# S5's inputs and outputs stored by tap, and the bonus sums moved into the first chunk of a fused decoder trunk

## The diff under test

`UIN` is stored by tap: all tokens at position 0 of their block, then position 1, and so on. TensorE's S5 products then read rows of 132 adjacent elements, and so does the skip step. The two VectorE operations that fill `UIN` (out of PSUM, in token order) write through a permuted view, in two halves each, and the two last products of S5's GLU write back to token order. The bonus sums leave the stretch ahead of the chunks: bonus 0 stands between chunk 0's first products and its transposes, and bonus 1 to 5 stand behind the five levels of chunk 0; VectorE's multiplication stands ahead of each level's masks. They use banks 6 and 7, so chunk 0's first `removed` step, which writes there, moves behind the levels.

```diff
-        UIN4 = UIN[:, :, :].rearrange("p s (b l) -> p s l b", l=S5_L)
+        UIN4 = UIN[:, :, :].rearrange("p s (l b) -> p s l b", l=S5_L)
...
-                pe.wait_ge(S("s5_ucp"), 2)
-                for m in range(PAIRS):
-                    pe.wait_ge(S("rk"), m + 1)
-                    if some(m - 1):
-                        pe.wait_ge(S("bonus"), m - 1)
+                def bonus(m):
+
+                    if m == 0:
+                        pe.wait_ge(S("rk"), PAIRS)
+                    else:
+                        pe.wait_ge(S("bonus"), m)
                     for h in range(2):
-                        x = mm(BK[:, 4 + 2 * (m % 2) + h, 0:HT], BONES[:, :], SIG[:, m, h * HT:h * HT + HT])
+                        x = mm(BK[:, 6 + h, 0:HT], BONES[:, :], SIG[:, m, h * HT:h * HT + HT])
                     x.then_inc(S("bonus_mm"), 1)
...
+                            pe.wait_ge(S("bonus"), PAIRS)
...
                 pe.wait_ge(S("tilde"), 1)
-                pe.wait_ge(S("bonus"), PAIRS)
                 for p in range(PAIRS):
                     products(0, p)
+                bonus(0)
...
                                 for q in range(G3):
-                                    removed_pair(c, 0, q)
+                                    if c:
+                                        removed_pair(c, 0, q)
...
                             corrected(c, n, g, n == levels - 1)
-                    for g in range(1 if not short else 0, 2):
+                        if c == 0:
+                            bonus(n + 1)
+                    for g in range(1 if c and not short else 0, 2):
...
                     if u >= 20:
-                        scaled("in0", UIN[:, u - 20:u - 19, :], n, slot)
+                        by_tap = lambda ap: ap.rearrange("p (b l) -> p b l", l=S5_L)
+                        ve.wait_ge(S("w_used"), n + 1)
+                        for h in range(2):
+                            o = UIN4[:, u - 20, :, S5_NB // 2 * h:S5_NB // 2 * (h + 1)].rearrange("p l b -> p b l")
+                            x = tt(o, by_tap(BK[:, 2 * slot + h, 0:HT]), by_tap(RSTI[:, h, 0:HT]), ALU.mult)
+                        x.then_inc(S("ps_free"), 1)
                         return
...
-                for m in range(PAIRS):
+                def bonus(m):
+
                     ve.wait_ge(S("bonus_mm"), m + 1)
-                    tt(halves(SIG[:, m, 0:T]), bk(4 + 2 * (m % 2), 2), halves(RKV[:, 2 * PAIRS + m, 0:T]), ALU.mult)\
+                    tt(halves(SIG[:, m, 0:T]), bk(6, 2), halves(RKV[:, 2 * PAIRS + m, 0:T]), ALU.mult)\
                         .then_inc(S("bonus"), 1)
...
                     for n in range(levels):
+                        if c == 0:
+                            bonus(n)
...
+                    if c == 0:
+                        bonus(PAIRS - 1)
...
-                    u = UIN[:, t, :].rearrange("p (b a l) -> p a l b", a=2, l=2)
                     for b in range(2):
-                        x = stt(u[:, b], u[:, b], PRM[:, PC_SD + t:PC_SD + t + 1],
-                                BK[:, 4 - 4 * t + b, 0:2 * S5_NB].rearrange("p (l b) -> p l b", l=2), ALU.mult, ALU.add)
+                        u = UIN[:, t, 2 * S5_NB * b:2 * S5_NB * (b + 1)]
+                        x = stt(u, u, PRM[:, PC_SD + t:PC_SD + t + 1], BK[:, 4 - 4 * t + b, 0:2 * S5_NB], ALU.mult, ALU.add)
...
-                        tt(PT2[:, k % 2, :], GLS[:, t, :], UIN[:, t, :], ALU.mult).then_inc(S("mx"), 1)
+                        tt(PT2[:, k % 2, :].rearrange("p (b l) -> p l b", l=S5_L),
+                           GLS[:, t, :].rearrange("p (l b) -> p l b", l=S5_L), UIN4[:, t], ALU.mult).then_inc(S("mx"), 1)
```

More of the change, by code:

```diff
@@ L1620, in _ @@
                             solved(c - 1)
-                        if n == LEVELS - 1:
+                        if c and n == LEVELS - 1:
                             removed(c, 0)
@@ L1628, in _ @@
                             taken(c + 1, p)
-                    if short:
+                    if short or c == 0:
                         removed(c, 0)
-                    else:
+                    if not short:
                         taken(c + 1, 4)
```

## What the kernel has to compute

```python
def rwkv7_mix(p, ...):
    ...
    _, y = lax.scan(rwkv7_step, state0, xs)
    ...                                        # group norm of y
    bonus = jnp.sum(r * k * r_k, axis=-1, keepdims=True) * v
    return (y + bonus).reshape(bsz, length, RWKV_DIM) * g

def s5_mix(u, ...):
    bu_re = jnp.einsum('gnc,blgc->blgn', bb_re, ug)
    bu_im = jnp.einsum('gnc,blgc->blgn', bb_im, ug)
    _, _, h_re, h_im = lax.associative_scan(complex_linear_combine, elems, axis=1)
    y = (jnp.einsum('gcn,blgn->blgc', c_re, h_re)
         - jnp.einsum('gcn,blgn->blgc', c_im, h_im)).reshape(bsz, length, S5_DIM)
    y = jax.nn.gelu(y + d_skip * uf)
    return y * jax.nn.sigmoid(y @ glu_w + glu_b)
```

## Where the time went without the edit

| | |
|---|---|
| median of 3 runs | 1551.03 us (1549.85 to 1552.6) |
| profiled execution, its own time | 1551.88 us |
| its span in the trace | 1550.2 us |
| TensorE busy | 1475.7 us (95%) |
| VectorE busy | 867.2 us (56%) |
| ScalarE busy | 693.6 us (45%) |
| chain that ended last | TensorE 89%, ScalarE 4%, VectorE 3% |
| granted TensorE clock | 0.998 of full |
| first product of chunk 0 starts (timeline) | 186.19 us |
| the window 171.4 to 179.2 us (S5 input products) | TensorE busy 7.80 of 7.80 us |
| the window 179.2 to 185.2 us (bonus sums) | TensorE 6.00, VectorE 3.54 of 6.00 us |
| the window 192.4 to 212 us (most of chunk 0) | TensorE 16.31, VectorE 8.63, ScalarE 8.28 of 19.6 us |
| the window 382.6 to 398.3 us (`states_out`) | TensorE 15.70, VectorE 12.45 of 15.70 us |
| first product of `out0` starts (timeline) | 410.53 us |

### Its profile

One profiled execution on the slowest core, in us unless ns is written; L12 is line 12 of the kernel. 1 busy time (PEld: TensorE's weight loads), 2 busy tenths in 40 slices (PEclk: granted clock), 3 DMA queues, 4 the chain that ended last, 5 costly groups with the idle time before them and its releaser, 6 DMA issues.

```text
span 1550.2 us, 39380 instructions
## 1 busy us (share of the span) xinstructions
PE 1475.7 (95%) x16474; PEld 1385.0 (89%) x16474; DVE 867.2 (56%) x1487; ACT 693.6 (45%) x1120; POOL 118.6 (8%) x257
## 2 busy tenths in 40 slices
PE   8999977778999999999999999999899999999998
PEld 7899877677799999999999999955699999999886
DVE  5678844453656676665333544366456667665222
ACT  5556243345445444443223687377535434443111
POOL 1450194030000000000000000000000000000000
PEclk9999999999999999999999999999999999999999
DMA  5223000001123323323332222320023332333331
GB/s 158 68 60 92 22 5 4 5 4 34 41 86 91 95 84 91 94 82 107 91 97 66 78 81 82 93 103 1 15 82 95 95 95 84 92 95 107 93 93 73
DMA packets 210749, 113.67 MB, mean 73 GB/s; under 512 B 8032, under 2 KB 207410, under 8 KB 210642
## 3 DMA queue, kind: packets, MB, share of 16 engines
q1 hardware_dynamic: 210034, 109.93, 24.5%
q10 hardware_dynamic: 608, 2.16, 0.4%
HBM read 109.95 MB, written 2.13 MB: 72 GB/s over the span
## 4 chain that ended last, share of the span: by engine, by line
PE 89%; ACT 4%; issue 3%; DVE 3%; SPq 1%; DMA 0%; DVEq 0%; ACTq 0%
PE BK L668 86%; PE BK L1246 2%; ACT XB L1304 1%; ACT PTT L1304 1%; SPq L398 0%; ACT L1304 0%; DVE WLO L1817 0%; DVE SS L1817 0%; ACT ALL L1304 0%; ACT WHI L1304 0%; PE BK L1180 0%; ACT PR L1304 0%; DMA PRAW<-in_ffn_conv_b_dram 0%; DVE MQA L1817 0%; DVE TM L1817 0%
## 5 line engine op out<-in xcount | busy, mean ns | idle before, releaser
L1817 DVE TENSOR_TENSOR WLO<-RAW,WHI 128x1024 fp32r<-128x1024 f32 (+1 forms) x182 | 236.2, 1298 | 135.8 <-ACT WHI L1304 134.8
L1304 ACT ACTIVATE WHI<-RAW 128x1024 fp32r<-128x1024 f32 (+1 forms) x182 | 202.6, 1113 | 224.4 <-PE BK L668 223.5
L668 PE MATMUL BK<-YNH,WHI 128*128 128x264 f32 (+1 forms) x1216 | 248.2, 285 | 0.0
L668 PE MATMUL BK<-YNL,WHI 128*128 128x264 f32 (+1 forms) x1216 | 247.4, 285 | 0.0
L668 PE MATMUL BK<-YNH,WLO 128*128 128x264 f32 (+1 forms) x1216 | 247.4, 285 | 0.0
L668 PE MATMUL BK<-XNH,WHI 128*128 128x258 f32 (+1 forms) x1056 | 216.3, 286 | 0.6 <-DVE XNL L1824 0.6
L668 PE MATMUL BK<-XNH,WLO 128*128 128x258 f32 (+1 forms) x1056 | 213.5, 284 | 0.0
L668 PE MATMUL BK<-XNL,WHI 128*128 128x258 f32 (+1 forms) x1056 | 213.0, 283 | 0.0
L668 PEld LDWEIGHTS BK<-YNH,WHI 128*128 128x128 f32 x1216 | 189.2, 188 | 0.3 <-issue 0.2
L668 PEld LDWEIGHTS BK<-YNL,WHI 128*128 128x128 f32 x1216 | 188.6, 188 | 0.0
L668 PEld LDWEIGHTS BK<-YNH,WLO 128*128 128x128 f32 x1216 | 188.2, 189 | 0.0
(11 more groups left out here) (299 smaller groups left out, 2252.8 us busy)
## 6 DMA issues: line engine op xcount, KB each, us to landing
RAW<-in_ffn_w_up_dram SPq DMA_DIRECT2D x88, 512.0 KB, 3.9
RAW<-in_ffn_w_down_dram SPq DMA_DIRECT2D x32, 704.0 KB, 4.7
RAW<-in_odd_w_in_dram SPq DMA_DIRECT2D x24, 512.0 KB, 3.9
RAW<-in_even_w_in_dram SPq DMA_DIRECT2D x22, 512.0 KB, 3.9
CB<-cum_dram SPq DMA_DIRECT2D x8, 528.0 KB, 8.3
RAW<-in_even_w_out_dram SPq DMA_DIRECT2D x8, 512.0 KB, 4.2
RAW<-in_odd_w_out_dram SPq DMA_DIRECT2D x8, 512.0 KB, 4.1
XIN<-in_x_dram ACTq DMA_DIRECT2D x4, 512.0 KB, 5.7
```

Source lines behind the costliest of these rows:

```text
L668: return pe.matmul(o, l, r, start=start, stop=stop, skip_group_check=check)
L1304: return nc.scalar.activation(o, i, f, **kw)
L1817: return nc.vector.tensor_tensor(o, x, y, op)
```

## A guess before measuring

The prediction took TensorE to bound the kernel, with losses between 171 and 192 us and around 383 to 410 us. Its terms, -6.9 + 3.5 - 3 + 1.2 = -5.2 us, gave 1545.8 us, range 1542.3 to 1549.2 us.

## Timing with the edit

About level: a run takes 0.29% less time than it did.

The changed kernel took 1548.88 us (median of 7 runs, 1544.76 to 1551.76) against 1552.6 us for the kernel before beside it (7 runs, 1549.85 to 1554.88): a ratio of 0.9971, with a 95% interval of 0.9957 to 0.9984, or 4.5 us less by the ratio (the two medians lie 3.7 us apart). Timed once more, beside a later experiment, it came to 0.9962 (0.9949 to 0.9974), 5.9 us less.

A forecast was written before the change was run, and what follows sets the result against it.

The forecast's parts named there:

- The start of the chunks is set by VectorE: Ahead of the chunks: VectorE's last copy sets the start, so products begin near 179.3 us instead of 186.2, 6.9 us saved.
- The scattered writes of `UIN`: Ahead of the chunks: VectorE's strided writes make its last copy later, 0.6 us for each of two tiles.
- The faster input products: S5 input products ahead of the chunks: 7.80 us, of which reading non-adjacent columns loses some 3 us.
- The cost of the bonus sums 1 to 5 in chunk 0: Chunk 0: little TensorE wait hides them and VectorE's work pushes the masks; 0.7 us in each of five levels, 3.5 us.
- The first bonus sum fits into a wait: Chunk 0: the first bonus, 1.02 us of TensorE, fits in a wait for VectorE.
- The S5 outputs: S5 outputs: adjacent reads save 4.5 us over 40 passes, VectorE becomes the limit, skip step gets faster; 3 us in all.
- The scattered writes at the end: End of S5's GLU: the last two scattered products cost about 0.6 us each and delay out0, 1.2 us back.
- The strongest way to the other side: Chunk 0 levels stretch 8.6 us, S5 outputs save nothing, scattered writes cost double: about 1554 us; chance of slower 0.05.

## Looking back

### Why the prediction was right, and which of its steps were not

The forecast was 5.2 us less, 1545.8 us with a range of 1542.3 to 1549.2 us, as the sum of four terms: 6.9 us saved ahead of the chunks, 3.5 us given back in chunk 0, 3 us saved in the S5 outputs, 1.2 us given back by scattered writes. The measured gain was 4.5 us in one comparison (1548.88 us, 0.3 us inside the upper end of the range) and 5.9 us in another (1545.14 us).

The gain comes with the storage of S5's inputs by tap: with that alone the kernel took 1547.13 against 1551.02 us, a ratio of 0.9971 (0.9960 to 0.9982), as much as the whole change in its first comparison, and with the move of the bonus sums alone 1551.08 against 1551.02 us, 1.0001 (0.9992 to 1.0010). In the traces it lies in two places: TensorE's S5 output products read adjacent columns, and the stretch from the first of them to the GLU fell from 17.61 to 14.73 us, 2.9 us; and ahead of and in chunk 0 the start came 7.5 us sooner, of which the bonus sums inside the chunk took 5.8 us back. With the storage alone the outputs gave the same 2.9 us; the trace's 1.4 us ahead of chunk 1 go with where the clock fell.

- **The start of the chunks is set by VectorE.** This held. The stretch from the S5 input products to chunk 0's first product fell from 14.71 to 7.23 us (7.5 us; 6.9 were forecast), and the product waited 1.46 us for VectorE's last copy. The scattered writes of `UIN` cost 0.38 us a tile (1.08 against 0.70 us), not 0.6: that figure was the skip step's 1.29 us less the 0.70 us of a plain multiplication, two different operations, and the skip step takes 0.88 us even on adjacent elements. The faster input products (3.9 us less, 3 forecast) were not in the sum, and by themselves they were nearly worthless: with the storage by tap alone the chunks began 0.49 us sooner, since the bonus sums then waited for VectorE. With the move alone the chunks began 5.1 us sooner, since then the input products on TensorE set the start. Only both together gave 7.5 us.
- **The cost of the bonus sums 1 to 5 in chunk 0** was the term that was mis-sized: 0.7 us in each of five levels, 3.5 us, was forecast. From the first level's copy to chunk 1 the change takes 17.47 us against 11.70 us, and 12.14 us with bonus sums 1 to 5 left out; the sums cost 5.3 us, about all of their time on TensorE (5 times 1.09 us). I had taken a level to have slack since TensorE waits at its start, but that wait is short (0.23 us). And I had spread the cost evenly, while three levels took 0.9 to 1.1 us each and the fourth 0.2 us; 2.2 us lie at the end, where the step that needs the sums' banks waits for the last of them and chunk 1's transposes stand behind it.
- **The first bonus sum fits into a wait.** This held. Up to the first level's copy the changed kernel took 10.85 us in a trace in which the clock stayed up (that of the kernel with idle products added in the GLU, far behind), and 10.84 us with that sum moved ahead of chunk 0's first products, so it was free in its place. In three traces the clock fell ahead of or in chunk 0's first products, and with the sum in its place the stretch took 11.50 to 12.12 us; no run shows such a fall without the sum. The falls of the clock were in no term of the forecast.
- **The S5 outputs.** Right in mechanism and size (3 us forecast, 2.9 us measured): a strided pass went from 0.27 us (2.13 us for eight) to 0.15 us (1.17 us for eight), the skip step from 1.29 to 0.88 us, and TensorE then waited 2.00 us for ScalarE's GELU behind VectorE, so 2.9 of the 4.8 us that the products became shorter reached the GLU. The Trainium skill, "SBUF — State Buffer", Specifications (TRN2), says that SBUF has 16-byte cachelines and needs at least two hits per line for full bandwidth. The trace agrees: every fourth f32, one to a line, took TensorE 7.80 us for the input products, and adjacent ones 3.88 us.
- **The scattered writes at the end.** They were to delay the first part of the output projection (`out0`) by 1.2 us. The last took 1.14 us instead of 0.71 us, but from the first GLU product to `out0` and from there to the end a trace with them and a steady clock took 8.70 and 1139.4 us, and the one without them and a steady clock 8.70 and 1139.6 us. The term was nil.

So the sum came out near the measurement because its misses cancelled, which is luck: 1.8 to 2.3 us too little given back in chunk 0, 1.2 us too much at the scattered writes, 0.6 us too little saved ahead of the chunks, and 0.8 us saved up to the first level's copy, where the clock had fallen in the trace of before, that was in no term.

What the move of the bonus sums adds to the storage by tap is not shown by the times: 0.9971 for the storage alone, 0.9971 and 0.9962 for both. In the traces the stretch from the S5 input products to chunk 1 took 37.40 us with the storage alone, and with both 36.20 us, or 35.53 us where the clock stayed up: 1.2 to 1.9 us.

The strongest way to the other side was forecast as about 1554 us: every level stretched by the full time of TensorE and VectorE (8.6 us), nothing saved in the S5 outputs, and scattered writes at double cost. By its own terms it comes to about 1555.1 us, and to 1554 us only with the scattered writes at single cost. It was wrong in the outputs above all, which kept their 2.9 us; and the five sums cost 5.3 us, about TensorE's time, and not TensorE's and VectorE's together.

### What to carry to other kernels

A saving in front of a join is worth what the other arm leaves of it: here 3.9 us of TensorE were worth 0.5 us alone (1.4 us of the rest went to a fall of the clock), and together with a move that alone gave nothing they made 2.4 us more than the move in the stretch ahead of the chunks. Work moved into a chain of short dependent steps is not hidden because the engine has some idle time in each; compare its length with the wait between two steps (1.09 us against 0.23 us), and look for what must wait for its last piece. Where executions scatter by more than the change, divide the trace into stages by named starts: the start of the chunks and the S5 outputs repeated to 0.02 us, while the spans of before and of the change were equal. And look where a difference lies before it is put down to a change: 1.6 us that stood behind `out0` lay in the attention of layer 1.

### What the runs showed of the hardware that I had not expected

- The granted clock of TensorE fell for some 3 to 7 us around the start of chunk 0 or in the GLU in six of the eight traces, at places with waits of 1 to 2 us, and where it fell differed between kernels. The clock was either at full speed (2.4 GHz) or at half (1.2 GHz). In the GLU it fell in both traces of the change and made the stretch from the first GLU product to `out0` 11.2 us instead of 8.7 us; in the trace of before it fell for less long, and the stretch took 10.1 us. But a fall does not always cost: with bonus sums 1 to 5 left out it came sooner (0.50 granted from 394 to 396 us), the first GLU products took 2.56 instead of 2.05 us, the wait behind them shrank from 2.14 to 1.18 us, and the stretch took 8.7 us all the same. Nor do the waits alone tell where it falls: with the same code and the same wait of 1.46 us ahead of chunk 0 it fell in both traces of the change (0.60 and 0.59 granted from 177 to 180 us) and not in the one with idle products added in the GLU (1.00). The Trainium skill, "TensorE: Matmul & The Clock Gate", Part 1, says that the clock is throttled by default and that activity releases it; the trace with idle products in the GLU's waits agrees, with 1.00 granted all through the GLU, but the kernel with the move of the bonus sums alone had 1.00 there too, without them.
- The same code took between 158.2 and 161.8 us in chunks 1 to 8. Waits of TensorE for which the profile names no releaser ("issue") were 31.0 us in the longest of these stretches and 26.2 to 27.3 us in the other seven, the one of 160.3 us among them (26.7 us). What they wait for was not tried.
- A strided f32 operation of VectorE (every fourth element, 528 in all, read and written) took 1.29 us, the same on adjacent elements 0.88 us, in two instructions each.
